# Two tiles of the second column half ahead of the first half's last tile in two output projections

## The chip, the cores and the metric

One core of one Trainium2 chip runs the whole program. The metric is device time in microseconds (us) of one execution. The median of three runs of the kernel before is 880.56 us (880.46 to 880.78).

## The reference, cut to what matters

The program is one mixing block and then a block of two layers over 256 tokens of width 1024, in float32. The change touches the end of the attention in each of the two layers: MLA in layer 0, MoBA in layer 1. Around it the reference computes this (cut):

```python
mod = (c_act @ mod_w[i] + mod_b[i]).reshape(B, 6, D)[:, :, None, :]
...
return merge_heads(o) @ w_o          # end of mla_mixer and of moba_mixer: 256 x 1024 by 1024 x 1024
...
x = layer_norm(DEEPNORM_ALPHA * x + mod[:, 2] * y, ln_g[i, 0], ln_b[i, 0])
hin = x * (1.0 + mod[:, 4]) + mod[:, 3]
y = conv_ffn(hin, ffn_w_in[i], ffn_conv_w[i], ffn_conv_b[i], ffn_w_out[i])
```

So `hin`, the input of the feed-forward part, needs the whole projection (a layer norm runs over all 1024 columns) and the two modulation vectors `mod[:, 3]` and `mod[:, 4]`.

## The kernel before, in words

**The list of steps.** `order()` writes one list of steps by hand-made rules; afterwards each engine runs its part of the list, in the order of the list. Waits are on semaphores that the producing step raises. A step that stands later in the list of an engine starts after all its earlier ones there.

**Weights.** Every weight tile (128 x 1024, 512 KB) is loaded by SP (`load`, L2531), split into a rounded part by ScalarE (`hi`, L2096) and a remainder by VectorE (`lo`, L1520). A product is three matmuls (L1279 to L1281). `W.next` hands out a tile and prepares the tile that is four further on in `weight_units()`; with each it issues the `lo` of the tile before that.

**The projection.** `proj_a` computes the 256 x 1024 result in two column halves (`cb` 0 and 1) of 512, each as two PSUM banks, one for each half of the tokens (`t` 0 and 1). A half takes four weight tiles (`q` 0 to 3), and tile `q` multiplies the heads 2q and 2q+1. A tile is one `row` step for each `t`, 12 matmuls of 512 columns in all. The order before is `q` 0, 1, 2, 3 of the first half, then 0, 1 and, together, 2 and 3 of the second. When a half is full, `resid` runs on VectorE for each `t`: `res_m` (L1973), `res_a` (L1982), `res_s` (L1991). After the second half come `res_z` (L1998 to L2005, POOL L2476) and the normalization `ln_fin` (VectorE L2013, ScalarE L2345 and L2351).

**The attention beside it.** The heads are made by a generator of 21 steps, two (head, t) pairs to a head. Step 18 holds the transposes of the last pair (`tp`, L1464) and ends head 6 (`fin_o`: ScalarE L2286, then VectorE L1835, which writes the operand of the projection); step 19 is a product alone (`pv`, L1488); step 20 ends head 7. `with_heads` forces the generator on until the two heads that a tile wants are in the list.

**The counters.** `W.step` is called when a tile is done (share 1.0) and after a forced attention step (share 0.65). Each side task has a rate; share times rate is added to its counter, and for each whole 1 it issues a piece. For MoBA the attention has rate 0.87 and the modulation 0.5. For MLA the attention has 1.6, and the modulation has rate -5.0, which means: one piece if the planner's own figure for VectorE lags TensorE's by less than 5.0 and TensorE's has moved on by more than 2.0 since the last piece. From the moment `W.still` is set, in front of the last two tiles, until the transposes of the next phase are listed, no side task issues anything.

**The modulation.** For the vector (i, 4) the last pieces are these: `mod_v` with k = 7 (VectorE L1607); one empty piece for i = 1 and two for i = 0; then `mod_one` (TensorE L1374) with `mod_sum` (ScalarE L2159); then `mod_pe` (TensorE L1383) with five tiny VectorE instructions (L1621 to L1642, the last of them `mod_fin`). What has not been issued by the end of the projection is issued by `until(i, 4)`, the first line of `modulated`, which is called after the second `ln_fin` has been added. Behind it `modulated` lists five `mod_k` tiles (TensorE L1365, eight instructions each), the transposes of the first token half (`tr`, L1293), one more `mod_k`, the transposes of the second, and then the scaled and split copies (`xf` on VectorE L1565 and on ScalarE L2124, `xh` L2130, `xt_lo` L1589) that the first matmuls of the feed-forward part (`blk2`) read.

**As the list stands before.** In MoBA the modulation's counter is at 0.875 and the attention's at 0.227 when the third tile and step 18 have been issued; two forced steps (19 and 20) and three tiles follow before `W.still`, and `mod_one` comes out right after the sixth tile. In MLA the modulation issues a piece after the third, the fifth and the sixth tile (lags 4.2, 4.4, 2.8), none after the fourth (lag 6.0, the six `resid` steps have just been added), so that `mod_one` comes after the sixth tile and `mod_pe` is left to `until`.

**Loads for the next phase.** `Between` loads the `mod_w` tiles of the vector (i, 5) over the attention's buffers. Its first loads wait for head 7 (`fin_o`, 7), and every load that SP has behind them waits too.

Of the kernel before, what the change touches and what calls it, by code (L numbers as in the profile page):

```python
# [30 lines left out]
LAST = [9, 8]  # L31

SIDE = 14


MLSTM = ("ml_ac", "ml_em", "ml_e", "ml_d", "ml_h", "ml_sq", "ml_ms")
# [3 lines left out]
def cost_pe(kind, a):  # L40

    if kind == "row":
        return 1.4 * len(a[2])
    if kind in ("blk", "blk2"):
        return 0.354 * (len(a[10]) if kind == "blk" else 16)
    if kind == "fo":
        return 0.7 * a[5] / 512
    if kind == "sc":
        return 0 if a[0] == "dsa" else 0.215 * (1 + a[1] % 2) * (2 if a[0] == "mla" else 1)
    if kind in ("tp", "pv", "ml_o"):  # L50
        return {"tp": 0.109, "pv": 0.218, "ml_o": 0.43}[kind] * (of(a[0], a[1])[1] + 1 if kind != "ml_o" else a[1] + 1)
    return {"tr": 0.22 * len(a[2]) if kind == "tr" else 0, "mod_k": 0.45, "mod_one": 0.7, "mod_pe": 0.3, "ml_s": 0.7,
            "ix_p": 0.6, "sc2": 0.6, "pv2": 0.5}.get(kind, 0.0)


def cost_ve(kind, a):

    wide = {"ix_s": 0, "ix_k": 0, "dist": 0}
    if kind in wide:
        return {"ix_s": 0.75, "ix_k": 1.5, "dist": 0.6}[kind] * (1.0 + 0.3 * a[0])  # L60
    if kind in ("lo", "hi") or kind in ("ev_mv", "ev_av", "ev_k", "ev_v", "ev_q"):
        return 0.0 if kind == "hi" or a[4 if kind in ("lo", "ev_v") else 2 if kind in ("ev_av", "ev_q") else 3] != "V" \
            else 1.2 if kind == "lo" else 0.65
    if kind in ("sc", "norm"):
        return 0.47 if of(a[0], a[1])[1] else 0.35
    if kind == "ml_s":
        return 0.95 if a[1] else 1.3
    if kind == "tab":
        return (0.6, 0.9, 1.5, 1.2, 1.9)[a[0]]
    return {"lo_half": 0.65, "xt_s": 0.9, "xt_hl": 0.65, "xf": 0.25, "xt_m": 1.0, "xt_lo": 0.65, "mod_v": 1.25,  # L70
            "mod_row": 0.4, "mod_pe": 0.2, "mod_fin": 0.6, "gev": 0.7, "gate": 0.55, "ix_f": 0.5, "conv": 2.7,
            "silu": 0.7, "ml_o": 0.5, "ev_az": 0.65, "fin_dsa": 1.1, "fin_o": 0.43, "ev_mz": 2.0, "gated": 1.7,
            "ev_wo": 0.65, "pt2": 0.65, "ev_gate": 1.3, "rms2_r": 0.5, "gain": 1.25, "res_m": 0.65, "res_a": 0.65,
            "res_s": 0.65, "ev_cq": 0.8, "rope": 0.85, "ffn_a": 1.8, "ffn_g": 0.65}.get(kind, 0.0)
# [28 lines left out]
def weight_units():  # L103

    units = []

    def plan(name, n, cols=1024):
        units.extend((name, u, cols) for u in range(n))

    plan("w_iq", 5)  # L110
    plan("w_mqk", 8)
    plan("w_mv", 8)
    plan("w_aqk", 8)
    plan("w_av", 4)
    plan("w_az", 4)
    plan("w_moz", 16)
    plan("w_out", 6)
    plan("w_ple", 2)
    units.extend(("w_out", u, 1024) for u in range(6, 12))
    plan("w_gate", 8)  # L120
    plan("mla_c", 4)
    plan("mla_kr", 2)
    plan("mla_uv", 2)
    for g in range(2):
        units.extend([("mla_uk", g, 1024), ("mla_uq", 2 * g, 1024), ("mla_uq", 2 * g + 1, 1024)])
    plan("mla_o", 8)
    for i in range(2):
        if i == 1:
            plan("moba_v", 8)
            for h in range(0, 8, 2):  # L130
                for n_ in ("q", "k"):
                    units.extend((f"moba_{n_}", h + e, 1024) for e in range(2))
            plan("moba_o", 8)
        for u in range(11):
            for n_ in ("a", "b"):
                units.extend((f"ffn_{n_}{i}", 2 * u + e, 1024) for e in range(2))
            if 0 < u <= LAST[i]:
                units.extend((f"ffn_o{i}", 2 * u - 2 + e, 1024) for e in range(2))
        units.extend((f"ffn_o{i}", u, 1024) for u in range(2 * LAST[i], 22))
    return units  # L140


def order():
# [5 lines left out]
    def add(*step):  # L149
        steps.append(step)  # L150
        clock["pe"] += cost_pe(step[0], step[1:])
        clock["ve"] = max(clock["ve"], clock["pe"]) + cost_ve(step[0], step[1:])

    bank, raw, part, wk = Turn(8), Turn(7), Turn(4), Turn(3)
    pb, pt, gp, wq = Turn(4), Turn(3), Turn(3), Turn(4)
    first = {}
    have = set()
# [7 lines left out]
    def free_raw(slot):  # L165
        if slot[0] not in gone:
            raw.put(slot[0])

    def prior(kind, use):

        i, n = use
        return (kind, i, n - 1) if n > 1 else first.get((kind, i))

    def load(src, n=1024):
        s = raw.get()
        add("load", s, prior("raw", s), src, n)
        return s

    units = weight_units()

    class Stream:
# [84 lines left out]
    W = Stream()  # L266
# [31 lines left out]
    def proj_a(x, nk, name, base, blocks, evac, tail=False, before=None):  # L298
        nq = nk // 2
        for cb in range(blocks):  # L300
            bs = [bank.get(), bank.get()]
            q = 0
            while q < nq:
                m = 2 if tail and cb == blocks - 1 and q == nq - 2 else 1
                if before:
                    before(cb, q)
                if m == 2:
                    W.still = True
                got = [W.next(name, base + cb * nq + q + e) for e in range(m)]
                for t, b in enumerate(bs):  # L310
                    add("row", x, nk, got, q, t, b, prior("bank", b), q + m == nq)
                    if q + m == nq:
                        evac(t, cb, b)
                        bank.put(b[0])
                q += m
                for u, p in got:
                    W.done(p)

    def split_pairs(tag, banks):

# [169 lines left out]
    class Between:  # L490
# [23 lines left out]
        def tiles(self, n):  # L514
            for _ in range(n):
# [5 lines left out]
                add("mod_k", self.i, self.m, self.k, s, self.b, prior("bank", self.b))  # L521
                if s[0] < SIDE:
                    free_raw(s)
# [13 lines left out]
    def until(i, m):  # L537
        while ("mod", i, m) not in have:
            if m in (2, 5):
                next(between[-1])  # L540
            else:
                next(mod[0][0])
# [10 lines left out]
    b = bank.get()  # L553
# [249 lines left out]
    def before_gate(cb, q):  # L803
        if (cb, q) == (0, 2):
            mod[0][1] = 0
        if (cb, q) == (1, 0):
            free = [("gated", 1, 0), ("gated", 1, 1), ("tr", "hm1", 2)]
            vs.append(Between(0, 2, [(SIDE, ("mod_one", 0, 1)), (SIDE + 2, ("ix_sel", 1)), (SIDE + 7, ("fin_dsa", 3))] +
                              [(SIDE + 3 + n, free) for n in range(4)], 1, 2.0))

# [42 lines left out]
    def resid(r, i, t, q, n, b):  # L853

        W.finish(gn[0])
        until(i, 5 if r else 2)
        ends = 256 * q + n == 1024
        s = wk.get()
        add("res_m", r, i, t, q, n, b, s, prior("wk", s))
        if i == 0 and t == 1 and ends:  # L860
            have.add(("r2", r))
        if t == 1 and q == (0 if r else 2) and not final:
            add("ln_fin", r, i, 0)
        add("res_a", r, i, t, q, n, s)
        wk.put(s[0])
        add("res_s", r, i, t, q, n)
        if ends:
            add("res_z", r, i, t)
            if final:
                for c in range(2):  # L870
                    add("out_g", t, c, final[0])
                for c in range(2):
                    add("out", t, c, final[1])

    def ffn(i):
# [48 lines left out]
        for u in range(11):  # L924
            if i == 0 and u == 9:
                late.append(Between(1, 2, [(SIDE, ("r2", 0))] + [(SIDE + 8 + n, mla_end) for n in range(6)], 1, 1.0))
            if i and u == 8:
# [36 lines left out]
    b = bank.get()  # L964
    u, p = W.next("mla_kr", 0)
    add("blk", "m00", 8, u, p, 0, b, prior("bank", b), 0, False, True, range(8))
    W.done(p)
    u, p = W.next("mla_kr", 1)
# [27 lines left out]

    def with_heads(i, task):
        def before(cb, q):
            while cb == 0 and not (("ot", i, 2 * q) in have and ("ot", i, 2 * q + 1) in have):
                next(task[0])  # L1000
                W.step(SHARE)
        return before
# [8 lines left out]

    def before_mla_o(cb, q):
        with_heads(0, mt)(cb, q)
        if (cb, q) == (1, 0):
            vs.append(Between(0, 5, [(SIDE + 8 + n, ("fin_o", 0, 7)) for n in range(6)], 2, 2.0))

    proj_a("ot0", 8, "mla_o", 0, 2, lambda t, cb, b: resid(0, 0, t, 2 * cb, 512, b), True, before_mla_o)
    mla_end = ("fill", *bank_last(steps))
    add("ln_fin", 0, 0, 1)
    mod[0][1] = MOD_PACE[2]  # L1020
# [19 lines left out]
        proj_b("m10", 8, "moba_k", h, 2, lambda j, b: ev_k(1, h + j, b))  # L1040
    def before_moba_o(cb, q):
        with_heads(1, moba)(cb, q)
        if (cb, q) == (1, 0):
            vs.append(Between(1, 5, [(SIDE + 1, ("r2", 1))] + [(SIDE + 8 + n, ("fin_o", 1, 7)) for n in range(6)], 1, 2.0))

    proj_a("ot1", 8, "moba_o", 0, 2, lambda t, cb, b: resid(0, 1, t, 2 * cb, 512, b), True, before_moba_o)
    moba_end = ("fill", *bank_last(steps))
    add("ln_fin", 0, 1, 1)
    mod[0][1] = MOD_PACE[4]
# [1637 lines left out]
```

## Time and profile before

| what | value |
|---|---|
| median of three runs | 880.56 us |
| the profiled execution | 880.37 us, of which its span 878.6 us |
| TensorE matmul busy | 854.5 us, 97% of the span |
| VectorE busy | 666.8 us, 76% |
| ScalarE busy | 457.9 us, 52% |
| mean granted TensorE clock | 0.998 |

Busy time is summed over matmuls that overlap, with modelled ends, so a TensorE that is 97% busy is one that seldom waits, not one at its peak. A number in square brackets at the end of a row of the timeline is the time that the engine stood idle before it, and behind it what ended the wait.

### The profile page before, as it was taken

The page shows a single profiled execution, that of the slowest core. Times are in us where ns is not written, and L with a number is a line of the kernel's source. Part 1 is how long each engine was busy: PE and PEld are TensorE (multiplying, and loading weights), DVE is VectorE, ACT ScalarE, POOL GpSimd, SP SyncE. Part 2 cuts the span into 40 slices and gives each one's busy share as a digit, 9 for nine tenths or more (in the row PEclk, how much of TensorE's full clock was granted, in tenths as well). Part 3 has the DMA queues.
Part 4 walks back from the last instruction along what each step waited for, and adds up shares of the span by engine and source line. Part 5 has one row for each costly group of instructions (what it writes and reads, how often), then busy time and mean ns, then how long its engine had stood idle before and what let it go on. Part 6 is the DMA issues. An engine that isn't in the chain of part 4 may idle for free. (4 is left out here: it accounts for less than half of the span.)

```text
span 878.6 us, 14632 instructions
## 1 busy us (share of the span) xinstructions
PE 854.5 (97%) x5810; PEld 751.8 (86%) x5810; DVE 666.8 (76%) x1096; ACT 457.9 (52%) x737; POOL 70.1 (8%) x61
## 2 busy tenths in 40 slices
PE   9999999999999999999999999999999999999996
PEld 8989987777876987699999999689977899999995
DVE  6698796888887988799658757797777876566567
ACT  5564554554456545475454454365563854454450
POOL 1100001000001120012201000110000101001011
PEclk9999999999999999999999999999999999999999
DMA  9856664566775861989748795379627876646501
GB/s 345 299 182 219 200 216 154 193 202 242 270 296 221 290 223 29 405 315 361 279 152 269 273 392 189 105 272 351 216 72 297 315 298 200 210 150 198 186 1 48
DMA packets 56916, 200.67 MB, mean 228 GB/s; under 512 B 6600, under 2 KB 7936, under 8 KB 56848
## 3 DMA queue, kind: packets, MB, share of 16 engines
q1 hardware_dynamic: 55808, 196.50, 63.5%
q0 software_dynamic: 1040, 3.24, 1.2%
q8 instruction: 46, 0.75, 0.4%
q14 instruction: 22, 0.18, 0.1%
HBM read 198.57 MB, written 1.08 MB: 227 GB/s over the span
## 5 line engine op out<-in xcount | busy, mean ns | idle before, releaser
L1279 PE MATMUL ps<-XT,wsp 128*128 128x256 f32 x760 | 215.0, 283 | 2.1 <-issue 1.6
L1280 PE MATMUL ps<-XT,wsp 128*128 128x256 f32 x760 | 212.1, 279 | 0.0
L1281 PE MATMUL ps<-XT,wsp 128*128 128x256 f32 x760 | 211.9, 279 | 0.0
L1520 DVE TENSOR_TENSOR wsp<-ring,wsp 128x1024 fp32r<-128x1024 f32 x136 | 165.9, 1228 | 8.2 <-ACT wsp L2096 8.2
L2096 ACT CAST wsp<-ring 128x1024 fp32r<-128x1024 f32 x136 | 141.3, 1046 | 56.9 <-PE ps L1281 48.6
L1279 PEld LDWEIGHTS ps<-XT,wsp 128*128 128x128 f32 x760 | 142.7, 188 | 5.5 <-issue 3.6
L1280 PEld LDWEIGHTS ps<-XT,wsp 128*128 128x128 f32 x760 | 142.6, 188 | 0.5
L1281 PEld LDWEIGHTS ps<-XT,wsp 128*128 128x128 f32 x760 | 142.5, 188 | 0.0
L1279 PE MATMUL ps<-wsp,ra 128*128 128x512 f32 (+1 forms) x256 | 97.8, 382 | 3.9 <-DVE ra L1835 2.1
L1281 PE MATMUL ps<-wsp,ra 128*128 128x512 f32 (+1 forms) x256 | 97.0, 379 | 0.0
L1280 PE MATMUL ps<-wsp,ra 128*128 128x512 f32 (+1 forms) x256 | 96.6, 377 | 0.0
L1506 DVE SCALAR_TENSOR_TENSOR wk<-ps,cols,wk 128x255 f32<-128x255 f32 (+1 forms) x88 | 36.3, 475 | 71.2 <-ACT wk L2390 71.0
L1520 DVE TENSOR_TENSOR wsp<-arena,wsp 128x1024 fp32r<-128x1024 f32 x67 | 82.5, 1235 | 7.3 <-ACT wsp L2096 7.3
L2096 ACT CAST wsp<-arena 128x1024 fp32r<-128x1024 f32 x67 | 70.0, 1045 | 27.9 <-PE ps L1281 26.2
L1279 PE MATMUL ps<-XT,ra 128*128 128x256 f32 x288 | 81.3, 282 | 0.0
L1280 PE MATMUL ps<-XT,ra 128*128 128x256 f32 x288 | 80.7, 280 | 0.0
L1281 PE MATMUL ps<-XT,ra 128*128 128x256 f32 x288 | 80.7, 280 | 0.0
L1279 PE MATMUL ps<-wsp,XT 128*128 128x512 f32 x180 | 74.2, 412 | 3.4 <-issue 2.2
L1280 PE MATMUL ps<-wsp,XT 128*128 128x512 f32 x180 | 71.1, 395 | 0.0
L1281 PE MATMUL ps<-wsp,XT 128*128 128x512 f32 x180 | 71.1, 395 | 0.0
L2494 POOL TENSOR_TENSOR ra<-wk,ra 128x512 fp32r<-128x512 f32 x22 | 40.7, 1852 | 307.5 <-ACT ra L2403 307.5
L1279 PEld LDWEIGHTS ps<-wsp,ra 128*128 128x128 f32 x256 | 48.1, 188 | 16.3 <-issue 4.2
(279 smaller groups left out, 1534.2 us busy)
## 6 DMA issues: line engine op xcount, KB each, us to landing
ring<-in_mod_w SPq DMA_DIRECT2D x47, 512.0 KB, 4.6
arena<-in_mod_w SPq DMA_DIRECT2D x46, 512.0 KB, 6.4
ring<-in_ffn_o SPq DMA_DIRECT2D x27, 512.0 KB, 4.8
ring<-in_ffn_a SPq DMA_DIRECT2D x26, 512.0 KB, 5.3
ring<-in_ffn_b SPq DMA_DIRECT2D x26, 512.0 KB, 5.0
arena<-in_ffn_b SPq DMA_DIRECT2D x18, 512.0 KB, 4.9
arena<-in_ffn_a SPq DMA_DIRECT2D x18, 512.0 KB, 4.9
arena<-in_ffn_o SPq DMA_DIRECT2D x17, 512.0 KB, 4.8
```

What stands on the lines that cost most here:

```text
L1279: pe.matmul(o, l[0], r[0], start=start, stop=False)
L1280: pe.matmul(o, l[0], r[1], start=False, stop=False)
L1281: return pe.matmul(o, l[1], r[0], start=False, stop=stop)
L1506: ve.scalar_tensor_tensor(o[:, sh:256], src[:, q * 256:(q + 1) * 256 - sh], scale(tap, q), o[:, sh:256], MUL, ADD).then_inc(*done("V", top ...
L1520: ve.tensor_tensor(w[:, 1024:1024 + n], raw[slot[0]][:, 0:n], w[:, 0:n].bitcast(f32), SUB).then_inc(*done("V", "lo", u, also=[("raw", *slo ...
L2096: ac.copy(parts[p[0]][:, 0:n], raw[slot[0]][:, 0:n]).then_inc(*done("A", "hi", u))
L2494: po.tensor_tensor(gp[g[0]][:, 512:1024], wk[s[0]], gp[g[0]][:, 0:512].bitcast(f32), SUB).then_inc(*done("G", "ffn_lo", i, u, also=[("wk", ...
```

## The change

A new function `proj_o` takes the place of `proj_a` in the two output projections. The weight tiles are loaded and used in the order `HALVES`: tiles 0, 1, 2 of the first half, tiles 0, 1 of the second (numbers 4 and 5), tile 3 of the first, and then tiles 2 and 3 of the second together (6 and 7), as before in one step with `W.still` set. `resid` of the first half comes behind tile 3, as before. The four PSUM banks of both halves are held at once from number 4 on. `Between` is made in front of tile 3 of the first half where it was made in front of tile 0 of the second.

```diff
+HALVES = (0, 1, 2, 4, 5, 3, 6, 7)
...
-    plan("mla_o", 8)
+    units.extend(("mla_o", u, 1024) for u in HALVES)
...
-            plan("moba_o", 8)
+            units.extend(("moba_o", u, 1024) for u in HALVES)
...
+    def proj_o(x, name, evac, before):
+
+        bs = {}
+        for j, n in enumerate(HALVES):
+            cb, q = n // 4, n % 4
+            if j == len(HALVES) - 1:
+                continue
+            if q == 0:
+                bs[cb] = [bank.get(), bank.get()]
+            before(cb, q)
+            last = j == len(HALVES) - 2
+            if last:
+                W.still = True
+            got = [W.next(name, n + e) for e in range(2 if last else 1)]
+            for t, b in enumerate(bs[cb]):
+                add("row", x, 8, got, q, t, b, prior("bank", b), q + len(got) == 4)
+                if q + len(got) == 4:
+                    evac(t, cb, b)
+                    bank.put(b[0])
+            for u, p in got:
+                W.done(p)
...
-            while cb == 0 and not (("ot", i, 2 * q) in have and ("ot", i, 2 * q + 1) in have):
+            while not (("ot", i, 2 * q) in have and ("ot", i, 2 * q + 1) in have):
...
-        if (cb, q) == (1, 0):
+        if (cb, q) == (0, 3):
             vs.append(Between(0, 5, [(SIDE + 8 + n, ("fin_o", 0, 7)) for n in range(6)], 2, 2.0))
...
-    proj_a("ot0", 8, "mla_o", 0, 2, lambda t, cb, b: resid(0, 0, t, 2 * cb, 512, b), True, before_mla_o)
+    proj_o("ot0", "mla_o", lambda t, cb, b: resid(0, 0, t, 2 * cb, 512, b), before_mla_o)
...
-    proj_a("ot1", 8, "moba_o", 0, 2, lambda t, cb, b: resid(0, 1, t, 2 * cb, 512, b), True, before_moba_o)
+    proj_o("ot1", "moba_o", lambda t, cb, b: resid(0, 1, t, 2 * cb, 512, b), before_moba_o)
```

## Rows read from the trace of the kernel before

**Rows 1.** The page's busy times: engine, us, share of the span, instructions.
```profile
PE 854.5 (97%) x5810; PEld 751.8 (86%) x5810; DVE 666.8 (76%) x1096; ACT 457.9 (52%) x737; POOL 70.1 (8%) x61
```
**Rows 2.** TensorE's waits over the span: us in total, times, longest.
```profile
PE ps L1279 <- DVE ra L1835: 2.3, 7, 0.5
```
**Rows 3.** Timeline of TensorE, end of the MLA projection and the transposes: start, us.
```profile
349.09 0.47 PE L1279 MATMUL ps<-wsp,ra 128*128 128x512 f32 x1 [0.29 <-DVE ra L1835]
...
357.67 0.64 PE L1374 MATMUL ps<-R,cst 128*32 128x256 f32 x8
...
368.13 1.27 PE L1293 MATMUL ps<-cst,X 128*128 128x128 f32 x8
...
371.23 0.35 PE L1279 MATMUL ps<-XT,wsp 128*128 128x256 f32 x1 [0.82 <-issue]
```
**Rows 4.** The same of the MoBA projection.
```profile
662.01 0.47 PE L1279 MATMUL ps<-wsp,ra 128*128 128x512 f32 x1 [0.29 <-DVE ra L1835]
...
663.45 0.50 PE L1279 MATMUL ps<-wsp,ra 128*128 128x512 f32 x1 [0.50 <-DVE ra L1835]
...
671.30 0.64 PE L1374 MATMUL ps<-arena,cst 128*32 128x256 f32 x8
671.87 0.50 PE L1279 MATMUL ps<-wsp,ra 128*128 128x512 f32 x1
...
677.58 0.38 PE L1383 MATMUL ps<-cst,msum 128*128 128x128 f32 x2
677.89 0.64 PE L1365 MATMUL ps<-R,cactr 128*32 128x256 f32 x8
...
680.18 1.09 PE L1293 MATMUL ps<-cst,X 128*128 128x128 f32 x8
...
681.77 1.27 PE L1293 MATMUL ps<-cst,X 128*128 128x128 f32 x8
...
684.86 0.35 PE L1279 MATMUL ps<-XT,wsp 128*128 128x256 f32 x1 [0.81 <-issue]
```
**Rows 5.** Timeline of SP in MoBA: the first load behind the wait for head 7.
```profile
663.42 0.33 SPq L2531 DMA_DIRECT2D arena<-in_mod_w  x1
```
**Rows 6.** Timeline of VectorE, end of MLA.
```profile
350.77 0.69 DVE L1973 TENSOR_TENSOR wk<-ps,R 128x512 f32<-128x512 f32 x1
...
354.88 2.34 DVE L1520 TENSOR_TENSOR wsp<-ring,wsp 128x1024 fp32r<-128x1024 f32 x2
358.60 1.23 DVE L1520 TENSOR_TENSOR wsp<-ring,wsp 128x1024 fp32r<-128x1024 f32 x1 [1.38 <-ACT wsp L2096]
361.34 0.69 DVE L1973 TENSOR_TENSOR wk<-ps,R 128x512 f32<-128x512 f32 x1 [1.51 <-PE ps L1281]
...
368.04 0.16 DVE L1621 TENSOR_TENSOR small<-ps,cols 128x8 f32<-128x8 f32 x1
...
369.12 0.99 DVE L1565 TENSOR_SCALAR wk<-ps,small 128x256 f32<-128x256 f32 x2
```
**Rows 7.** Timeline of ScalarE, end of MLA: the first scaled copy.
```profile
369.13 0.56 ACT L2124 ACTIVATE wk<-ps,small 128x256 f32<-128x256 f32 x1 [0.33 <-DVE small L1642]
```
**Rows 8.** Timeline of ScalarE, end of MoBA.
```profile
672.01 0.37 ACT L2159 COPY msum<-ps 128x256 f32<-128x256 f32 x1 [2.31 <-PE ps L1374]
...
681.35 1.09 ACT L2351 ACTIVATE X<-X,small 128x256 f32<-128x256 f32 x2
682.76 0.56 ACT L2124 ACTIVATE wk<-ps,small 128x256 f32<-128x256 f32 x1 [0.32 <-DVE small L1642]
```
**Rows 9.** Timeline of VectorE, end of MoBA: the second half's first `res_m`.
```profile
674.98 0.69 DVE L1973 TENSOR_TENSOR wk<-ps,R 128x512 f32<-128x512 f32 x1 [2.94 <-PE ps L1281]
```
**Rows 10.** Stretches at the kernel's end: us, busy of PE, PEld, DVE, ACT, POOL, granted clock, DMA.
```profile
870.00:872.00 2.00, 0.77 (x7) 0.56 (x5) 1.90 (x7) 0.00 (x0) 0.00 (x0) 1.00 0.00 0
...
874.00:876.00 2.00, 0.00 (x0) 0.00 (x0) 2.00 (x4) 0.00 (x0) 0.54 (x1) 0.78 0.00 0
```
**Rows 11.** Timeline of TensorE at the kernel's start.
```profile
1.09 5.11 PE L1301 MATMUL ps<-arena 128*128 128x128 f32 x28 [1.09 <-DVE arena L1514]
...
7.99 1.28 PE L1301 MATMUL ps<-arena 128*128 128x128 f32 x10
```

More of the change, by code:

```diff
@@ L1042, in before_moba_o @@
         with_heads(1, moba)(cb, q)
-        if (cb, q) == (1, 0):
+        if (cb, q) == (0, 3):
             vs.append(Between(1, 5, [(SIDE + 1, ("r2", 1))] + [(SIDE + 8 + n, ("fin_o", 1, 7)) for n in range(6)], 1, 2.0))
-    proj_a("ot1", 8, "moba_o", 0, 2, lambda t, cb, b: resid(0, 1, t, 2 * cb, 512, b), True, before_moba_o)
+    proj_o("ot1", "moba_o", lambda t, cb, b: resid(0, 1, t, 2 * cb, 512, b), before_moba_o)
     moba_end = ("fill", *bank_last(steps))
```

## The prediction

> **What bounds the kernel now.** I read the page's busy times first. TensorE is busy 97% of the span and no other engine comes near [rows 1], so a gain has to be TensorE idle time that goes, and a loss is any new idle time, unless a later wait swallows it. Next the list of waits: TensorE waits 2.3 us in all, seven times, for the remainder that `fin_o` writes on VectorE [rows 2]; the change moves tiles in between to cover such waits. Then the timelines of the two projections. In MLA tile 3 waits 0.29 us [rows 3]; in MoBA it waits 0.29 and then 0.50 us [rows 4]. That is 1.08 us, all that is to be won here. Last I followed what comes after the projection. The feed-forward part's first matmul waits 0.82 and 0.81 us [rows 3, 4], because the way there leads over VectorE and ScalarE: `resid`, `res_z`, `ln_fin`, transposes, scaled copies. At this join TensorE is not the bound, and whatever makes this chain late is paid in full.
>
> **What the change moves.** Arithmetic and loads stay the same. What changes is the order, and with it the moments at which the counters issue side work. So I counted the counters first.
>
> *MoBA.* After the third tile the modulation stands at 0.875, the attention at 0.227. Tile 4 gives 1.375: `mod_v` 7 goes out, 0.375 is left; the attention's 1.097 gives step 19. Tile 5 gives 0.875, and the attention's 0.967 gives nothing. In front of tile 3 step 20 is therefore still forced (0.875 + 0.325 = 1.2: the empty piece, 0.2 left). Tile 3 gives 0.7, and then `W.still` is set. Before, two forced steps and three tiles added 2.15 to 0.875 and reached 3; now one forced step and three tiles add 1.825 and reach 2.70. So `mod_one` no longer comes out. It falls to `until`, behind both `ln_fin`, and `mod_sum` with it.
>
> *MLA.* The attention's counter is 0.8 after step 18; tile 4 adds 1.6, so steps 19 and 20 both come behind tile 4 and are covered by tile 5. For the modulation the six `resid` steps are not in the list yet, so the lag is small: it is 2.4 after tile 4, 0.5 after tile 5 and 2.5 after tile 3, each under 5.0. The second empty piece goes out after tile 4, `mod_one` after tile 5, and `mod_pe` with its five VectorE instructions after tile 3, ahead of the last `lo` and of the second half's `resid`.
>
> **MoBA, the cost.** First TensorE. The waits of 0.29 and 0.50 go; step 20 now stands right in front of tile 3, and its head 7 is wanted by that tile's seventh product part. No row shows that distance; between 0 (the first three matmuls cover it) and 0.50 (the same wait before [rows 4]) I take 0.3, as the chain over ScalarE and VectorE stays and only `mod_v` 7 has left VectorE's queue. Gain 0.5. The slot of `mod_one` leaves too (671.30 to 671.87, 0.57 [rows 4]). The rows thus end at 677.58 - 0.5 - 0.57 = 676.5 instead of 677.58.
>
> Then VectorE. The two last tiles take 671.87 to 677.58, so 1.43 us for a tile and token half [rows 4]. The first half's bank 0 is full 5 such pieces before the end, 676.5 - 7.1 + 0.3 for the last result to land = 669.7. From there VectorE has six `resid` instructions (350.77 to 354.88: 4.11 us) and one `lo` (half of 2.34, 1.17) [rows 6], so it reaches the second half at 669.7 + 5.28 = 674.98, exactly where it starts now [rows 9]. TensorE's gain is therefore lost at this join already, and the normalization ends where it did: ScalarE at 681.35 + 1.09 = 682.44 [rows 8].
>
> Now the loss. ScalarE's list has `mod_sum` behind that normalization; before, it ran at 672.01, when ScalarE had idled 2.31 us [rows 8]. It ends at 682.44 + 0.37 = 682.8. Queued on TensorE behind `mod_pe`, which waits for it, are the five `mod_k`, both groups of transposes and one more `mod_k`. From 682.8 these take 0.31 (677.58 to 677.89), 2.29 (677.89 to 680.18) and 1.59 (680.18 to 681.77) [rows 4], and the first scaled copies need half of the second transposes, 0.45, and some 0.2 to land: 687.6. ScalarE's first scaled copy started at 682.76 [rows 8]. **MoBA: +4.9 us.** Before, the `mod_k` and the first transposes lay under the normalization; that cover is what goes. The five VectorE instructions are hidden under the `mod_k`.
>
> The Trainium skill bears on this in "TensorE: Matmul & The Clock Gate", section "Architectural detail: the array is 16× 32×32, not 1× 128×128": TensorE may pull weight loads ahead, while ScalarE and VectorE are strictly first in, first out. If ScalarE could instead run `mod_sum` at once, MoBA would cost nothing and the sum would be 881.8 without the clock's part below.
>
> **MLA, the cost.** Tile 3's first token half was full at 350.77, where `res_m` began [rows 6]. Now two tiles (2 x 2.85) and `mod_one` (0.57) stand in front of it and 0.29 of waiting goes: 356.75. VectorE then has the six `resid` instructions (4.11), the five tiny ones (368.04 to 369.12, 1.08) and a `lo` (1.17) in front of the second half [rows 6]: 363.1. Before, two `lo` were done at 357.2, one at 359.8, and VectorE waited 1.51 us until 361.34 [rows 6]. It is now 1.77 late, and the second transposes start at 368.13 + 1.77 = 369.9 [rows 3]. As the tiny instructions no longer stand behind the normalization, the scaled copy starts 0.65 after that, at 370.55, where it was 369.13 [rows 7]. **MLA: +1.4 us**; the bounds are 0 (VectorE keeps up) and 1.8 (nothing given back).
>
> **Loads.** The first load behind the wait for head 7 left at 663.42 in MoBA [rows 5]; head 7 now comes up to two tiles, 5.7 us, later, and `mod_w` and three quarters of the next weights with it. One feed-forward tile passes in front of that wait. In MoBA TensorE wants the `mod_k` 4.9 us later as well, in MLA head 7 is only one tile late. I cost this at nothing; without that cover it would be up to 5.7 us, which I don't expect.
>
> **The clock.** In MoBA TensorE ends `mod_one` at about 677.1 and starts again at 682.8, a pause of 5.7 us. Nothing before the kernel's end has such a pause. There the last matmul ended at about 870.8, and the granted clock is 0.78 in the stretch 874 to 876 [rows 10]: of the levels 2.4 and 1.2 GHz the lower held for 0.88 us of it, so the clock fell at about 875.1, 4.3 us after the last work. So I expect it to fall here too. For the price of a return I take the start: 28 instructions in 5.11 us, where ten of the same take 1.28 [rows 11]; 28 at that pace are 3.6, so 1.5 us were lost (I read that pace as the lower level; the granted clock doesn't record it there). Bounds: 0 and the whole chain at half speed, 0.31 + 2.29 + 1.59 + 0.65 = 4.8. I take 1.5.
>
> **Sum.** 4.9 + 1.4 + 1.5 = 7.8 on the profiled 880.37 is 888.2. The median of the three runs, 880.56, is 0.19 above that run; I leave that aside. 0.2% of the time, about what a measurement of this kernel can tell from no change, is 1.8 us.
>
> **The rivals.**
> - *The clock holds* through the pause. For it: the pause is only 1.4 us longer than the one known. 880.37 + 6.3 = 886.7. Chance 0.27.
> - *The clock stays low* until the feed-forward part is under way: 880.37 + 6.3 + 4.8 = 891.5. The Trainium skill, same page, section "HAM oscillation — how this bites in real kernels", says that a pause puts the clock back and that the work after it starts cold; by that rule this is the case if the short `mod_k` don't count for much. Chance 0.07.
> - *`mod_one` gets out in time* in MoBA, if I miscounted the counter by 0.3 or more: only MLA's loss stays, 880.37 + 1.4 = 881.8. Chance 0.09.
> - *Faster, or no slower*: the covered waits are what decides, because VectorE keeps up and the side work stays in time. All of 1.08 us is won: 879.3. It decides from the point where VectorE is through with the first half before the second is full, that is if its queue there is 1.8 us shorter than I count. For it: VectorE idles 1.51 us there now. Chance 0.07.
>
> The forecast itself has 0.50. The range 881.5 to 890.5 holds the forecast, the holding clock and the third rival, 0.86, and leaves 0.14 out. Slower by over 0.2% (above 882.3) are the forecast and the first two rivals, 0.84; the third and most of the fourth are within 0.2%, 0.13; 0.03 is left for faster.
>
> **What the new profile would show.** L1374 in MoBA stands behind the projection instead of inside it, and L2159 on ScalarE behind L2351; TensorE idles some 5.7 us in front of L1383, and the granted clock dips there. In MLA L1383 and L1621 stand in front of the last two tiles, and `res_m` of the second half starts without a wait for TensorE, some 1.8 us late. Tile 3 has no wait in MLA and one short wait in MoBA. I am wrong if L1374 still stands in front of MoBA's last tiles, or if the first matmul of the feed-forward part is not later in both layers.

## The result, and the profile after

The changed kernel takes 887.45 us (median of 6 runs, 886.78 to 887.74), the kernel before beside it 880.51 (6 runs, 880.17 to 880.78): 1.0077 times as long, 95% interval 1.0067 to 1.0087, so 6.9 us slower. The profiled spans are 885.7 and 878.6 us, 7.1 apart. Every code line stands 25 further down than in the kernel before (in the experiments a few lines more or fewer): `mod_one` is L1399, `mod_sum` L2184, `mod_pe` L1408, `mod_k` L1390, a projection matmul L1304, a transpose L1318, `res_m` L1998, a `lo` L1545, `ln_fin`'s scaling L2376.

The page's busy times and the row of the granted clock:

```profile
PE 856.3 (97%) x5810; PEld 752.1 (85%) x5810; DVE 666.6 (75%) x1096; ACT 457.6 (52%) x737; POOL 70.0 (8%) x61
...
PEclk9999999999999999999999999999998999999999
```

The work is the same to the instruction [rows 1]; TensorE is busy 1.8 us longer for it, and one slice of the clock, the 31st of 40 (664 to 686 us), is lower. TensorE's waits (us in total, times, longest):

```profile
PE ps L1408 <- ACT msum L2184: 5.4, 1, 5.4
...
PE ps L1304 <- DVE ra L1860: 1.5, 5, 0.4
...
PE ps L1318 <- ACT X L2376: 1.2, 1, 1.2
```

The waits for `fin_o`'s remainder fell from 2.3 to 1.5 us [rows 2], which is what the moved tiles cover. Two waits are new, and larger: 5.4 us for `mod_sum`, and 1.2 for a normalized X. The timeline of TensorE in MoBA shows the first (start, us):

```profile
656.75 0.33 PE L1489 MATMUL ps<-cst,pb 128*128 128x128 f32 x1 [0.76 <-DVE pb L1844]
...
668.91 0.50 PE L1304 MATMUL ps<-wsp,ra 128*128 128x512 f32 x1 [0.22 <-DVE ra L1860]
...
676.81 0.64 PE L1399 MATMUL ps<-arena,cst 128*32 128x256 f32 x8
682.85 0.69 PE L1408 MATMUL ps<-cst,msum 128*128 128x128 f32 x2 [5.41 <-ACT msum L2184]
683.47 1.08 PE L1390 MATMUL ps<-R,cactr 128*32 128x256 f32 x8
684.33 3.28 PE L1390 MATMUL ps<-arena,cactr 128*32 128x256 f32 x32
687.54 1.09 PE L1318 MATMUL ps<-cst,X 128*128 128x128 f32 x8
...
691.92 0.36 PE L1304 MATMUL ps<-XT,wsp 128*128 128x256 f32 x1 [0.70 <-issue]
```

ScalarE beside it:

```profile
678.47 0.29 ACT L2370 ACTIVATE small<-small 128x1 f32<-128x1 f32 x1 [3.42 <-POOL small L2501]
...
681.45 1.09 ACT L2376 ACTIVATE X<-X,small 128x256 f32<-128x256 f32 x2
682.45 0.35 ACT L2184 COPY msum<-ps 128x256 f32<-128x256 f32 x1
689.83 0.56 ACT L2149 ACTIVATE wk<-ps,small 128x256 f32<-128x256 f32 x1 [7.03 <-PE ps L1318]
```

`mod_one` stands behind the last tile and `mod_sum` behind the whole normalization, where it had run at 672.01 [rows 8]. Its input was there when `mod_one` ended, at 677.45, and ScalarE then stood idle until 678.47, yet `mod_sum` started only at 682.45: its place in ScalarE's list decides, not its input. `mod_pe`, at 677.58 in [rows 4], starts at 682.85, and `mod_pe` and the five `mod_k` then take 4.7 us (682.85 to 687.54), where they took 2.6 (677.58 to 680.18 in [rows 4]). The stretches of the profile show the clock beside it (us; busy of PE, PEld, DVE, ACT, POOL; granted clock; DMA share and GB/s):

```profile
678.00:680.00 2.00, 0.00 (x0) 0.00 (x0) 1.93 (x3) 1.50 (x3) 0.43 (x1) 1.00 1.04 414
680.00:682.00 2.00, 0.00 (x0) 0.00 (x0) 1.28 (x6) 1.15 (x4) 0.55 (x1) 0.57 1.01 403
682.00:684.00 2.00, 1.15 (x10) 0.59 (x14) 0.35 (x3) 0.80 (x3) 0.00 (x0) 0.50 1.04 416
684.00:686.00 2.00, 2.00 (x24) 0.89 (x20) 0.49 (x3) 0.00 (x0) 0.00 (x0) 0.50 1.04 399
686.00:688.00 2.00, 2.00 (x24) 1.06 (x17) 0.00 (x0) 0.00 (x0) 0.00 (x0) 0.72 1.02 401
688.00:690.00 2.00, 2.00 (x22) 1.41 (x20) 0.39 (x1) 0.17 (x1) 0.00 (x0) 1.00 1.02 412
```

The clock falls to 1.2 GHz (0.50) while TensorE idles, stays there for the `mod_k`, and is back at 2.4 GHz by the time the transposes run. 0.72 over 686 to 688 means 1.1 us at the lower level there, so the work from 682.85 to about 687.1 ran at half speed: 4.3 us, half of them lost.

In MLA no wait stands in front of tile 3 any more. `mod_pe` comes ahead of the last two tiles, and what is late is VectorE (first TensorE's timeline, then VectorE's):

```profile
357.99 0.38 PE L1408 MATMUL ps<-cst,msum 128*128 128x128 f32 x2
...
363.88 2.37 PE L1390 MATMUL ps<-arena,cactr 128*32 128x256 f32 x40
367.44 1.36 PE L1318 MATMUL ps<-cst,X 128*128 128x128 f32 x8 [1.19 <-ACT X L2376]
...
372.38 0.35 PE L1304 MATMUL ps<-XT,wsp 128*128 128x256 f32 x1 [0.45 <-issue]
```

```profile
356.79 0.69 DVE L1998 TENSOR_TENSOR wk<-ps,R 128x512 f32<-128x512 f32 x1 [1.87 <-PE ps L1306]
...
360.90 0.15 DVE L1646 TENSOR_TENSOR small<-ps,cols 128x8 f32<-128x8 f32 x1
...
361.78 1.22 DVE L1545 TENSOR_TENSOR wsp<-ring,wsp 128x1024 fp32r<-128x1024 f32 x1
362.92 0.68 DVE L1998 TENSOR_TENSOR wk<-ps,R 128x512 f32<-128x512 f32 x1
...
669.92 0.69 DVE L1998 TENSOR_TENSOR wk<-ps,R 128x512 f32<-128x512 f32 x1
...
675.15 0.68 DVE L1998 TENSOR_TENSOR wk<-ps,R 128x512 f32<-128x512 f32 x1
```

The second half's `res_m` starts at 362.92 without a wait, where it had waited until 361.34 for TensorE [rows 6]; both halves, the five tiny instructions and the `lo` run in one queue.

To set kernels beside each other I take two stretches of TensorE's timeline, each from the same matmul in the attention ahead (the one that waits 0.76 us for VectorE's `pb`; 343.65 and 655.99 in the trace of before, 343.91 and 656.75 in that of the changed kernel) to the feed-forward part's first matmul. That leaves out how early or late an execution comes there. The start of the MoBA stretch in the trace of before:

```profile
655.99 0.33 PE L1464 MATMUL ps<-cst,pb 128*128 128x128 f32 x1 [0.76 <-DVE pb L1819]
```

| kernel | median us | to its own before | MLA stretch | MoBA stretch |
|---|---|---|---|---|
| before | 880.2 to 880.5 | | 27.58 | 28.87 |
| changed | 887.45 | +6.94 | 28.47 | 35.17 |
| 1, MLA alone | 881.17 | +0.96 | 28.50 | 28.88 |
| 2, MoBA alone | 886.64 | +6.43 | | 35.76 |
| 3, `mod_one` in time | 880.48 | +0.27 | 28.47 | 28.22 |
| 4, `mod_one` late, old tile order | 887.12 | +6.91 | | 35.69 |
| 5, pause filled, too long | 888.95 | +8.41 | | |
| 6, MoBA alone, in time | 879.87 | -0.67 | 27.56 | 28.23 |
| 7, as 3, MLA's `mod_pe` as before | 880.40 | -0.14 | 27.97 | 28.23 |
| 8, as 7, `lo` behind the normalization | 891.23 | +10.69 | 26.98 | 28.30 |
| 9, pause filled, shorter | 885.76 | +5.34 | | 33.19 |
| 10, as 7, `lo` on GpSimd | 880.79 | +0.37 | 28.18 | 28.67 |

### The profile page after: what moved, and what is told of

It reads as the page before. It is cut to its first block and busy times, and to the rows that moved or that the text cites. A ratio compares the mean times of both kernels' runs of the same rounds, so it can differ in the third digit from the quotient of the medians.

```text
span 885.7 us, 14631 instructions
## 1 busy us (share of the span) xinstructions
PE 856.3 (97%) x5810; PEld 752.1 (85%) x5810; DVE 666.6 (75%) x1096; ACT 457.6 (52%) x737; POOL 70.0 (8%) x61
## 3 DMA queue, kind: packets, MB, share of 16 engines
HBM read 198.57 MB, written 1.08 MB: 225 GB/s over the span
## 5 line engine op out<-in xcount | busy, mean ns | idle before, releaser
L1304 PE MATMUL ps<-XT,wsp 128*128 128x256 f32 x760 | 215.1, 283 | 1.6 <-issue 1.1
L1545 DVE TENSOR_TENSOR wsp<-ring,wsp 128x1024 fp32r<-128x1024 f32 x135 | 164.7, 1227 | 4.7 <-ACT wsp L2121 4.7
L1304 PEld LDWEIGHTS ps<-XT,wsp 128*128 128x128 f32 x760 | 142.7, 188 | 5.0 <-issue 3.1
L1304 PE MATMUL ps<-wsp,ra 128*128 128x512 f32 (+1 forms) x256 | 97.9, 382 | 3.1 <-DVE ra L1860 1.3
L1545 DVE TENSOR_TENSOR wsp<-arena,wsp 128x1024 fp32r<-128x1024 f32 x68 | 83.7, 1235 | 10.5 <-ACT wsp L2121 10.5
L1304 PE MATMUL ps<-XT,ra 128*128 128x256 f32 x288 | 81.3, 282 | 0.0
L1304 PE MATMUL ps<-wsp,XT 128*128 128x512 f32 x180 | 74.2, 412 | 3.3 <-issue 2.2
L1304 PEld LDWEIGHTS ps<-wsp,ra 128*128 128x128 f32 x256 | 48.1, 188 | 15.0 <-DVE ra L1860 3.2
```

The costliest lines, as they stand in the source:

```text
L1304: pe.matmul(o, l[0], r[0], start=start, stop=False)
L1545: ve.tensor_tensor(w[:, 1024:1024 + n], raw[slot[0]][:, 0:n], w[:, 0:n].bitcast(f32), SUB).then_inc(*done("V", "lo", u, also=[("raw", *slo ...
```

## The experiments

**1 and 2: one projection each.** Either the `moba_o` or the `mla_o` units go back to their old order with `proj_a`, and `Between` to its old place; for the first (cut):

```diff
-            units.extend(("moba_o", u, 1024) for u in HALVES)
+            plan("moba_o", 8)
...
-    proj_o("ot1", "moba_o", lambda t, cb, b: resid(0, 1, t, 2 * cb, 512, b), before_moba_o)
+    proj_a("ot1", 8, "moba_o", 0, 2, lambda t, cb, b: resid(0, 1, t, 2 * cb, 512, b), True, before_moba_o)
```

> The new tile order in MLA's projection alone; MoBA's is as before. The theory (VectorE comes late to the second half, and nothing else happens in MLA): the feed-forward part's first matmul is about 1.2 us later than before, some of it is taken back in the tiles that follow, and the time is 0.8 to 1.2 us above before, about 881.5. If the later loads were what costs, MLA, whose first load behind head 7 moves too, would lose several us by itself, 884 or more. If the covered waits decide, MLA alone is 0.3 us faster.

> The new tile order in MoBA's projection alone; MLA's is as before. The theory (mod_sum behind the normalization on ScalarE, then the lower clock): the pause of about 5.4 us in front of mod_pe is there, the granted clock falls in it, and the time is about 6.3 us above before, 886.8. If the two projections disturb each other through the counters that run on from layer to layer, the losses of the two halves don't add up to the whole 7 us.

MLA alone costs 0.96 us (ratio 1.0011, interval 1.0003 to 1.0020), MoBA alone 6.43 (1.0072, 1.0059 to 1.0086). The sum, 7.4, is the change's 6.9 within what the intervals allow: two separate losses. The first `mod_w` load of MLA, which leaves at 352.76 in the trace of experiment 1 and at 349.69 in that of before, costs nothing there that shows.

**3: `mod_one` in time.** The new tile order stays; one line forces the step out ahead of MoBA's last two tiles:

```diff
     def before_moba_o(cb, q):
         with_heads(1, moba)(cb, q)
+        if (cb, q) == (1, 2):
+            next(mod[0][0])
```

> The changed kernel, and mod_one is forced out by hand ahead of MoBA's last two tiles, where it stood before; the tile order stays the new one. The theory (the order of the side work costs, not the order of the tiles): no pause, no dip of the granted clock, mod_sum again ahead of the normalization on ScalarE, and MoBA's whole loss goes: about 881.2, what MLA loses. If the tile order itself costs (the first half's remainder on VectorE right ahead of the second half's), most of the 6.3 us stays: 886 or more. If the later loads cost, the five mod_k stay late and slow: about 885.

880.48 us, ratio 1.0004 (0.9995 to 1.0013). TensorE's timeline, MoBA:

```profile
670.94 0.64 PE L1401 MATMUL ps<-arena,cst 128*32 128x256 f32 x8
...
677.21 0.38 PE L1410 MATMUL ps<-cst,msum 128*128 128x128 f32 x2
...
684.71 0.36 PE L1306 MATMUL ps<-XT,wsp 128*128 128x256 f32 x1 [0.82 <-issue]
```

`mod_pe` follows the last tile with no wait. The time is 0.7 us under the expected 881.2, as the whole loss of MoBA is gone and the stretch is even 0.65 us shorter than before: the tile order by itself is a small gain here, and one side step behind the wrong neighbour turned it into 6.3 us of loss. The first `mod_w` load leaves as late as in the changed kernel (668.62 here, 668.89 there), so a late load without a late `mod_one` costs nothing.

**4: `mod_one` late in the old tile order.** The kernel before, with the modulation's pace set to zero ahead of MoBA's sixth tile:

```diff
+        if (cb, q) == (1, 1):
+            mod[0][1] = 0
```

> The kernel before with its own tile order; in MoBA alone mod_one is held back until both normalizations are in the list, as in the changed kernel. The theory: the same pause in front of mod_pe and the same dip of the granted clock although no tile is moved, 6 to 7 us above before, about 887. If the tile order is what costs, this is no slower than before, 880.5. If the later loads are needed for the loss, the pause is there but the mod_k run at full pace: about 885.

887.12 us, ratio 1.0082 (1.0068 to 1.0095): the loss with no tile moved. TensorE's timeline:

```profile
676.69 0.64 PE L1376 MATMUL ps<-arena,cst 128*32 128x256 f32 x8
681.76 0.69 PE L1385 MATMUL ps<-cst,msum 128*128 128x128 f32 x2 [4.44 <-ACT msum L2161]
682.38 1.08 PE L1367 MATMUL ps<-R,cactr 128*32 128x256 f32 x8
683.24 3.64 PE L1367 MATMUL ps<-arena,cactr 128*32 128x256 f32 x32
```

SP's timeline, the first `mod_w` load:

```profile
663.18 0.33 SPq L2533 DMA_DIRECT2D arena<-in_mod_w  x1
```

It leaves as early as before [rows 5], and the `mod_k` are as slow as in the changed kernel. So it isn't the loads.

**5 and 9: the pause filled.** The changed kernel with 38, then 22, matmuls of the identity (a new step, `warm`) behind `mod_one` (the profile shows two records for each); nothing reads their results. Cut:

```diff
+        if (i, which) == (1, 1):
+            next(mod[0][0])
+            b = bank.get()
+            add("warm", 22, b, prior("bank", b))
+            bank.put(b[0])
         until(i, 1 if which == 0 else 4)
```

> The changed kernel with 38 matmuls more on TensorE, the identity by itself into a bank that nobody reads, queued behind mod_one and ahead of mod_pe in MoBA: they fill the pause of 5.4 us with work that is not needed and delay nothing that is. If the slow mod_pe and mod_k after the pause come from the lower clock, the granted clock stays up, the five mod_k take 2.3 us again instead of 4.1, and 2.1 us of the 7.0 come back: about 885.1. If they come from loads that arrive late, nothing comes back: 887.2.

> As the run before with extra matmuls in MoBA's pause, with 22 of them instead of 38. There one took 0.23 us, the 38 ended 3.0 us after mod_sum and held up mod_pe; 22 take 5.1 us, less than the pause of 5.4. If the lower clock is the cause of the slow mod_pe and mod_k: granted clock up all through, five mod_k in 2.3 us, and about 2.0 us under the changed kernel, 885.3. If not: 887.3.

With 38 the time rose to 888.95 us, a miss: they took 8.75 us (677.28 to 686.03) and held `mod_pe` up until 685.87, 3.0 us behind its place in the changed kernel. What failed is my count of their length: 38 in a pause of 5.4 us would be 0.14 us each, and one takes 0.23. With 22 it is 885.76, 1.6 us less over before than the changed kernel has (5.34 against 6.94). TensorE's timeline of the shorter one:

```profile
677.62 5.18 PE L1338 MATMUL ps<-cst 128*128 128x128 f32 x44
683.10 0.44 PE L1420 MATMUL ps<-cst,msum 128*128 128x128 f32 x2 [0.30 <-ACT msum L2196]
683.46 0.64 PE L1402 MATMUL ps<-R,cactr 128*32 128x256 f32 x8
683.92 1.91 PE L1402 MATMUL ps<-arena,cactr 128*32 128x256 f32 x32
...
690.19 0.35 PE L1309 MATMUL ps<-XT,wsp 128*128 128x256 f32 x1 [0.74 <-DVE XT L1626]
```

The granted clock in the stretches of `mod_pe` and the `mod_k`:

```profile
682.00:684.00 2.00, 1.70 (x22) 1.17 (x24) 0.46 (x4) 1.04 (x3) 0.00 (x0) 1.00 1.02 406
684.00:686.00 2.00, 2.00 (x38) 1.07 (x31) 0.48 (x3) 0.00 (x0) 0.00 (x0) 1.00 1.04 402
```

SP's timeline, for the loads:

```profile
669.13 0.33 SPq L2568 DMA_DIRECT2D arena<-in_mod_w  x1
```

The load is as late as the changed kernel's. The granted clock is 1.00 in every stretch from 674 to 690, the five `mod_k` take 2.3 us, and from `mod_pe` to the first feed-forward matmul it is 7.09 us (690.19 - 683.10) against 9.07 in the changed kernel (691.92 - 682.85). The clock's share is those 2.0 us. The longer filler gives the same 7.04. In experiments 2 and 4 it is 9.67, so beside the same 7.09 one fall of the clock cost 2.0 to 2.6.

**6: MoBA alone, with `mod_one` in time** (experiments 2 and 3 together).

> The new tile order in MoBA alone, with mod_one forced out ahead of the last two tiles; MLA as before. The theory: what the two covered waits give in MoBA is kept and MLA's loss of 0.96 doesn't arise, so 880.48 - 0.96 = 879.5, 0.7 us faster than before. If MoBA's second half started no earlier for it, this would equal before, 880.2.

879.87 us, 0.67 less than before, as worked out, but the ratio is 0.9993 with an interval of 0.9984 to 1.0002: by time this is not told from no change. The trace puts the 0.64 us in the right stretch.

**7: MLA's `mod_pe` back behind the normalization** (on top of 3).

```diff
     def before_mla_o(cb, q):
         with_heads(0, mt)(cb, q)
         if (cb, q) == (0, 3):
+            mod[0][1] = 0
```

> The changed kernel with mod_one in time in MoBA, and in MLA mod_pe with its five VectorE instructions left behind the normalization, where they were before. The theory (VectorE's backlog is MLA's loss): the second half's remainder starts 0.9 us earlier than in the changed kernel, 0.35 of which the five instructions take back behind the normalization: about 880.0. If the backlog is not what costs in MLA, this equals 880.48.

880.40 us, ratio 0.9997 (0.9988 to 1.0006), 0.4 above the expected 880.0 and by time not told from no change. The trace shows the effect: the MLA stretch falls from 28.47 to 27.97, the 0.5 expected. That leaves 0.39 us over before, for which the `lo` between the halves is the candidate; experiment 8 takes it out.

**8 and 10: that `lo` elsewhere** (on top of 7). First behind the normalization, then on GpSimd (both cut: the first leaves out the line that sets `lag` back, the second those that pass `on` to `low` and signal the `lo` from GpSimd):

```diff
             if last:
-                W.still = True
+                W.still, W.lag = True, LAG + 1
```

```diff
             if last:
                 W.still = True
+                W.on = "G"
             got = [W.next(name, n + e) for e in range(2 if last else 1)]
+            W.on = "V"
```

> The same kernel, and in both layers the one weight remainder that VectorE computes between the two halves is put behind the normalization, to where the feed-forward part begins. The theory: in MLA VectorE then waits for TensorE again and the second half starts as soon as its bank is full, some 0.8 us earlier, in MoBA some 0.3 us earlier: about 879.0. If the feed-forward part's first tiles have no room on VectorE for one remainder more, it is paid there: 880.0 or more.

> The new tile order in both layers, mod_one in time in MoBA, mod_pe left behind the normalization in MLA, and the one weight remainder between the two halves computed on GpSimd, which idles there, instead of VectorE. The theory: in both layers VectorE is through with the first half when the second is full, the covered waits become a gain at last: MLA's first feed-forward matmul 0.6 us earlier than before, MoBA's 0.3 us more than in the kernel with mod_one in time: 879.2 or less. If GpSimd's remainder (its only rows of this kind take 1.85 us for half the width, so about 3.7) slows VectorE beside it, 880.5 or more.

In experiment 8 the MLA stretch falls to 26.98, 0.6 under before: with the `lo` gone VectorE's backlog is gone and what the moved tiles cover is a gain at last. The kernel takes 891.23 us all the same (1.0118, 1.0104 to 1.0132), as the delayed `lo` is now what the feed-forward part waits for. TensorE's timeline, and the stretches behind it:

```profile
370.79 0.36 PE L1309 MATMUL ps<-XT,wsp 128*128 128x256 f32 x1 [0.82 <-issue]
...
375.40 0.58 PE L1309 MATMUL ps<-XT,wsp 128*128 128x256 f32 x1 [3.68 <-DVE wsp L1550]
```

```profile
372.00:374.00 2.00, 0.00 (x0) 0.00 (x0) 1.50 (x3) 1.91 (x4) 0.00 (x0) 0.97 1.03 410
374.00:376.00 2.00, 0.60 (x3) 0.60 (x4) 2.00 (x3) 2.00 (x3) 0.00 (x0) 0.50 1.01 399
```

A wait of 3.68 us here, a second such wait in MoBA, and again the lower clock behind them. Experiment 10 avoids that and still is no faster: 880.79, ratio 1.0003 (0.9994 to 1.0012), the stretches 0.21 and 0.44 longer than in experiment 7. VectorE's timeline in MLA, then GpSimd's:

```profile
356.49 0.69 DVE L2005 TENSOR_TENSOR wk<-ps,R 128x512 f32<-128x512 f32 x1 [1.88 <-PE ps L1313]
357.21 2.05 DVE L2014 TENSOR_TENSOR X<-X,wk 128x512 f32<-128x512 f32 x1
...
360.62 0.69 DVE L2014 TENSOR_TENSOR X<-X,wk 128x512 f32<-128x512 f32 x1
```

```profile
356.31 2.40 POOL L2450 TENSOR_TENSOR wsp<-ring,wsp 128x1024 fp32r<-128x1024 f32 x1 [35.20 <-ACT wsp L2128]
```

While GpSimd's `lo` runs, VectorE's sum of X and `wk` takes 2.05 us instead of 0.69: 1.36 lost for the 1.14 that the `lo` took there (361.78 to 362.92 in the changed kernel).

## Why the prediction came out as it did

The direction and the chain of events are as forecast, and 888.2 us stands against 887.45; the sizes of three terms are not as forecast. The terms, one by one:

- *`mod_one` falls to `until` in MoBA*: it stands behind the projection at 676.81, and experiments 3 and 4 show that this alone decides: forced out in time, no loss; held back in the old order, the whole loss. That ScalarE could run `mod_sum` at once, which would have made it 881.8, is out: it stood idle for 1.0 us in front of the normalization with the input there.
- *MoBA, +4.9*: mis-sized. The stretch is 6.30 longer; less the clock's 2.0 it is 4.3. What was off is VectorE's start. The forecast had the second half at 674.98, "exactly where it starts now". It is at 675.15, but this execution was 0.76 late already at 655.99, so that is 0.6 earlier. VectorE's 5.23 us between the halves (669.92 to 675.15) are the 5.28 of the sum; the first half was ready earlier than worked out, as more left TensorE's way than the sum has: from the matmul at the start of the stretch to the end of the product rows it is 1.53 us less (656.75 to 676.81 against 655.99 to 677.58), where the sum has 1.07. The wait for head 7 is 0.22, taken at 0.3.
- *MLA, +1.4*: mis-sized; the stretch is 0.89 longer. The second half starts 1.58 later (362.92 against 361.34), of which 0.26 is from ahead of this stretch, so 1.3 instead of 1.77. Half of that difference is that VectorE began 0.2 earlier, half that it took 6.13 us (356.79 to 362.92) and not 6.36. That VectorE's queue is the cause, experiments 7 and 8 show by taking out first the five tiny instructions, then the `lo`.
- *Loads at nothing*: right. The first `mod_w` load leaves later; experiment 3 loses nothing in MoBA with it, experiment 9 runs its `mod_k` at full pace with it, experiment 4 loses as much without it.
- *The clock, +1.5*: mis-sized; 2.0 by experiment 9, and 2.6 in the traces of experiments 2 and 4. The kernel's start was no measure for it. The rivals "holds" and "stays low until the feed-forward part" both fell: it fell in the pause and was back at the first transposes. The Trainium skill, "TensorE: Matmul & The Clock Gate", section "HAM oscillation — how this bites in real kernels", has the work after a pause start cold. The trace agrees: the work after this pause ran at the lower level for 4.3 us.
- *The fourth rival* (the covered waits decide) was wrong for this kernel and right about the tile order: with the side work in its place MoBA gains 0.65 us (experiments 3, 6, 7), and without VectorE's backlog MLA 0.60 (experiment 8). So "1.08 us, all that is to be won here" was too small: MLA's 0.60 stands against a listed wait of 0.29. What the rest is, no run takes apart. With that gain and MLA's smaller loss the third rival's case, made in experiment 3, came out at 880.48 and not 881.8.

The sum: 4.3 + 0.9 + 2.0 = 7.2, against 7.1 in the spans and 6.94 by the medians. The forecast's 7.8 was too high by 0.6 in MoBA and 0.5 in MLA, and too low by 0.5 in the clock; part of the closeness is that these cancel. What isn't settled is why 0.39 of MLA's loss is missing again by MoBA in the trace of the changed kernel: 656.75 - 372.38 is 284.37, in before 284.76. Experiment 1 shows only 0.15 of it, so it may lie within what two executions differ by.

## What to carry to other kernels

Where side work is issued by counters that tick with the tiles, a new tile order is also a new order of the side work; count the counters first, and look at which in-order engine each step then queues on and behind what. Ask of any pause on TensorE whether the clock falls in it: here that added 2 us to a wait of 5.4. And a `lo` that looks movable has a place for a reason: later it held up the next stage, on GpSimd it stretched VectorE's own instructions.

## What the runs showed of the hardware

In experiment 10 one kind of VectorE's instructions was held up beside GpSimd and another was not. Beside GpSimd's 128x1024 `lo` VectorE's `res_m`, which reads a PSUM bank, kept its 0.69 us (356.49), and the sum of X and `wk`, both in SBUF, took 2.05; in MoBA 2.15 beside a GpSimd instruction of 2.81. In both places the sum ends about 0.55 us after GpSimd's instruction (359.26 and 358.71; 672.43 and 671.89), as if it had been held until then; no run varies the operands or the order alone. The Trainium skill, "GPSIMD Engine Reference", section "1. Specifications", says that the two share their SBUF interfaces, with contention for VectorE's instructions that have two SBUF inputs; the trace agrees. I had also put GpSimd's `lo` at 3.7 us, from its half-wide rows of 1.85; it took 2.40 and 2.81.

The clock fell in a shorter pause than MoBA's too: in experiment 8 TensorE waited 3.68 us, until 375.40, and the granted clock was 0.97 from 372 to 374 and 0.50 from 374 to 376.
